# SyncE requests x of block 3 ahead of block 1's store in the output stage

### What is the reference?

```python
x = x + grid_pos_embed(n_lat, x.dtype)[None]          # SEQ 2048, D_MODEL 1024
h_lat = modulate(rms_norm(x, g_mix), sh1, sc1)
ux_l, uy_l, uf_l, ug_l = split_in_cols(h_lat @ w_in)
...                                                   # conv, two gated scans, Fourier mix
y_a = (y_lru * gelu(uy)) @ w_lru_out
y_b = fourier_mix(uf) @ w_f_out
g = sigmoid(ug)
merged = g[..., :D_MODEL] * y_a + g[..., D_MODEL:] * y_b
x = x + gt1 * (merged @ w_out)                        # the output stage
x = x + gt2 * sq_relu_mlp(modulate(rms_norm(x, g_mlp), sh2, sc2), w1, w2)
return rms_norm(x, g_final)
```

### What does the change do?

`load_residual(b)` is the old loop's body without the store. The load of block 3 now stands right behind that of block 2 and in front of `save(1)`. No wait is changed: it still waits for `v_mg` 16, which VectorE reaches at the end of `merge(1)`.

```diff
-        for b in range(4):
+        def load_residual(b):
             if b == 0:
                 e.wait_ge(v_yl, 8)
                 e.dma_start(out=pos2[:], in_=pos_d).then_inc(d_pos2, 16)
...
                 if b == 3:
                     e.wait_ge(v_mg, 16)
                 e.dma_start(out=xp[b][:, 4 * i:4 * i + 4, :], in_=x_d[b][:, 4 * i:4 * i + 4, :]).then_inc(d_xp[b], 16)
-            if b > 0:
-                save(b - 1)
-        save(3)
+
+        load_residual(0)
+        load_residual(1)
+        save(0)
+        load_residual(2)
+        load_residual(3)
+        for b in range(1, 4):
+            save(b)
```

### Where does the old version spend its time?

How to read it: one execution, slowest core, us unless ns; L and a number is a source line. 1 busy time by engine, 2 the same in 40 slices (tenths; PEclk the granted TensorE clock), 3 DMA queues, 4 the chain that set the end, 5 groups by cost and what they waited for, 6 DMA issues and landing times.

```text
span 1068.1 us, 14811 instructions; the slowest of 8 cores (1061.8 to 1068.1 us)
## 1 busy us (share of the span) xinstructions
PE 979.3 (92%) x5070; PEld 470.0 (44%) x5070; DVE 550.2 (52%) x754; ACT 496.7 (47%) x679; POOL 166.1 (16%) x166
## 2 busy tenths in 40 slices
PE   2588798999999889999997999999999999999996
PEld 0234433444444434344443444444444444444685
DVE  5588665677887787634477742124211421223224
ACT  3375464988898898713433453003310331023211
POOL 4101110533552300107314010000000000000000
PEclk9689899999999999999999999999999999999998
DMA  9973012454536323593245989902020102001202
GB/s 227 186 201 76 17 15 41 58 86 70 74 57 97 46 29 46 80 225 136 80 159 101 201 176 161 214 16 79 1 80 1 60 20 79 1 1 79 80 1 80
DMA packets 23098, 91.75 MB, mean 86 GB/s; under 512 B 2545, under 2 KB 7282, under 8 KB 15986
## 3 DMA queue, kind: packets, MB, share of 16 engines
q0 software_dynamic: 12960, 45.09, 27.4%
q1 hardware_dynamic: 10066, 45.71, 12.4%
HBM read 119.11 MB, written 16.78 MB: 127 GB/s over the span
## 4 chain that ended last, share of the span: by engine, by line
PE 77%; DVE 7%; DMA 7%; issue 5%; ACT 2%; POOL 2%; DVEq 0%; SPq 0%; ACTq 0%; POOLq 0%
PE bank L629 21%; PE bank L612 21%; PE bank L529 5%; PE bank L587 5%; PE bank L510 4%; PE bank L557 3%; PE bank L425 3%; DMA wma<-wma 3%; PE bank L495 3%; PE bank L437 2%; PE bank L406 2%; PE bank L574 2%; PE bank L518 2%; DMA xb<-x 1%; DMA wg_s<-wg 1%
## 5 line engine op out<-in xcount | busy, mean ns | idle before, releaser
L629 PE MATMUL bank<-hid,w_s 128*128 128x512 bf16 (+1 forms) x1280 | 222.5, 336 | 0.0
L612 PE MATMUL bank<-hT,w_s 128*128 128x512 bf16 x1024 | 222.3, 379 | 0.0
L629 PEld LDWEIGHTS bank<-hid,w_s 128*128 128x128 bf16 x1280 | 125.2, 98 | 96.7
L612 PEld LDWEIGHTS bank<-hT,w_s 128*128 128x128 bf16 x1024 | 100.2, 98 | 122.2 <-issue 2.3
L910 ACT ACTIVATE hid<-bank 128x512 bf16<-128x512 f32 x128 | 76.4, 597 | 133.3 <-PE bank L612 133.2
L1271 DVE TENSOR_TENSOR hid<-hid 128x512 bf16<-128x512 bf16 x128 | 53.6, 425 | 141.4 <-ACT hid L910 141.3
L1491 POOL TENSOR_SCALAR dg<-identf_s,vecs 128x128 bf16<-128x128 f32 x32 | 74.0, 2323 | 40.2 <-PE bank L437 40.2
L510 PE MATMUL bank<-hT,wg_s 128*128 128x512 bf16 x256 | 61.5, 387 | 4.8 <-ACT g2b L860 3.9
L587 PE MATMUL bank<-mg,wout_s 128*128 128x512 bf16 x256 | 58.2, 387 | 7.0 <-DVE xp L1246 4.4
L557 PE MATMUL bank<-hT,wg_s 128*128 128x512 bf16 x256 | 56.5, 379 | 3.2 <-ACT g L876 1.9
L425 PE MATMUL bank<-hT,wx 128*128 128x512 bf16 x256 | 57.7, 379 | 0.0
(11 more groups left out here) (165 smaller groups left out, 1249.1 us busy)
## 6 DMA issues: line engine op xcount, KB each, us to landing
w_s<-w POOLq DMA_DIRECT2D x16, 1024.0 KB, 29.0
xb<-x SPq DMA_DIRECT2D x8, 1024.0 KB, 12.0
wmb_s<-wmb POOLq DMA_DIRECT2D x16, 512.0 KB, 7.4
xp<-x SPq DMA_DIRECT2D x8, 1024.0 KB, 9.3
x_scr<-xp SPq DMA_DIRECT2D x8, 1024.0 KB, 9.8
wma<-wma POOLq DMA_DIRECT2D x4, 1024.0 KB, 20.4
x2a<-x_scr SPq DMA_DIRECT2D x4, 1024.0 KB, 6.2
x2b<-x_scr SPq DMA_DIRECT2D x4, 1024.0 KB, 8.8
```

Of the source, the lines that this page charges most:

```text
L612: ins = e.matmul(banks[W1B[i % 4]][:], lhsT=w1[:, ff, k, :], rhs=hT[:, b, k, :], start=k == 0, stop=k == 7)
L629: ins = e.matmul(banks[W2B[i % 3]][:, 0:cs.stop - cs.start], lhsT=w2[:, j, f, :], rhs=hid[:, f, cs], start=f == 0, stop=f == 31)
```

### What were the times without the change?

| | before |
|---|---|
| time, median of 3 runs | 1067.65 us (1066.96 to 1076.6) |
| span of the profiled execution, slowest core | 1068.1 us |
| spans of the eight cores | 1061.8 to 1068.1 us |
| PE busy | 979.3 us (92%) |
| DVE busy | 550.2 us (52%) |
| ACT busy | 496.7 us (47%) |
| POOL busy | 166.1 us (16%) |
| chain that ended last | PE 77%, DVE 7%, DMA 7%, issue 5%, ACT 2%, POOL 2% |

### What was predicted before the run?

TensorE was taken to bound the kernel, except where VectorE holds it up between the end of a merge and the residual. Forecast: 1067.65 - 6.2 = 1061.5 us, range 1059.0 to 1066.0.

### Did it help?

Run time went down by 0.58%.

| | before | after |
|---|---|---|
| time, median of 9 runs each | 1069.31 us | 1064.12 us |
| ratio, 95% interval | | 0.9942 (0.9919 to 0.9965) |
| span of the profiled execution, slowest core | 1068.1 us | 1062.8 us |
| PE busy | 979.3 us | 973.6 us |
| DVE busy | 550.2 us | 550.3 us |

The kernel became faster by 0.58%, which is 6.2 us of 1069.31; the interval reaches from 3.7 to 8.7 us. The ratio is taken from the fast runs alone, while the two medians in the table, of all nine runs each, are 5.2 us apart. No chain share tells where the time came from: the answer lies in 20 us of the output stage.

A forecast was written before the change was run, and what follows sets the result against it.

The forecast's parts named there:

- The main cause: Output stage: GpSimd's adds for block 3 coincide with VectorE's normalisations of block 1, 1.7 us each against a 684 ns median.
- Where the time would come from: Output projection after its first seven matmuls: 21.76 us in block 2, 15.54 in block 3, difference 6.2 us.
- Where TensorE waited: Output projection of block 2: TensorE waits for the residual behind VectorE's lengthened normalisations of block 1.
- The part of the clock: Output projection of block 2: 48 matmuls behind the wait run 1.7 us longer, 12.21 against 10.52, within the 6.2.
- When the adds would run: GpSimd's adds for block 3 follow those of block 2, ending at 544 to 550 us, before block 1's first normalisation.
- No loss beside the residual of block 1: Moved adds run beside block 1's residual without loss, as in block 0; its lines' views give at most 754 and 693 ns.
- The forecast danger: Adds slow block 1's residual: fifteen VectorE operations about 1 us longer each, less 2.3 us slack, cost 12.7 us; time 1074.2.
- What follows behind it: After the output stage: weight requests move forward, MLP starts about 6 us sooner, TensorE stays busy, gain is kept.

### Why was the prediction right?

**The main cause.** GpSimd's eight adds of positions for block 3 ran at the same time as VectorE's normalisations of block 1, and both read two operands from SBUF. The normalisations took up to 1.76 us instead of 0.68, TensorE waited behind them, and the output projection of block 2 lasted 21.05 us in the mean of the cores. Requesting x of block 3 ahead of the store lets the adds end before those normalisations begin, and the projection lasts 15.69 us. With only the adds put later and x of block 3 requested as before, it lasted 15.7 us too, and the kernel took 1067.9 us against 1071.4 (ratio 0.9962). With the transfers as changed and only the adds put back, it lasted 21.6 us, and the kernel took 1072.49 us (ratio 1.0014, so nothing was gained).

**Where the time would come from.** The prediction read it from a comparison inside one trace: the projection of block 2 took 21.76 us beside the adds and that of block 3 took 15.54 without them, so 6.2 us. On core 4 block 2 won 21.76 - 15.69 = 6.07 us. That core was among the worse: the mean of the eight is 21.05 - 15.69 = 5.36 us. Measured over nine runs each: ratio 0.9942 (0.9919 to 0.9965), 6.2 us of 1069.31. That this is the forecast 6.2 to the digit is luck: the interval holds everything from 3.7 to 8.7 us, and the medians are 5.2 us apart. The forecast time of 1061.5 us was 2.6 us too low, as it started from 1067.65, the median of three runs, where nine give 1069.31, and as one core's gain stood for all.

**Where TensorE waited.** The prediction named one wait, for the residual behind the normalisations. There were two. On core 4 that wait fell from 3.58 to 0.87 us, the wait for the merge, which the normalisations held up as well, fell from 2.20 to 0.53, and the 48 matmuls behind it took 10.52 us instead of 12.21. These are 2.71, 1.67 and 1.69, together the 6.07 us. The comparison with block 3 held all three, so the sum did not suffer.

**The part of the clock.** 1.7 of the 6.2 us were 48 matmuls that ran longer behind the wait of 3.58 us. In the trace before, the first 17 of them took 5.52 us, 325 ns each, against 219 ns (10.52 over 48) in block 3. The granted clock read 0.50, the level of 1.2 GHz, from 571.5 to 573.0 us, and 1.00, the level of 2.4 GHz, from 574.0; ahead of the fall TensorE had stood idle for 2.20 and 3.58 us. After the change it stands idle for 0.53 and 0.87 us, the granted clock is 1.00 over 550 to 582, and the whole run takes 10.52 us. The page "TensorE: Matmul & The Clock Gate" of the Trainium skill (The HAM clock gate) tells of a gate that sets the clock by how busy TensorE has been. By that rule, the trace agrees: with the waits short the 1.7 us come back. Before the change seven of the eight cores lost clock in this way and one did not, whose waits were 1.35 and 3.35 us. On another core the clock fell to 0.50 behind the first wait, of 2.41 us, and nine matmuls took 3.74 us instead of 2.10. So the length of the one wait behind which the prediction put the 1.7 us does not decide it.

**When the adds would run.** Forecast: between those of block 2 and 544 to 550 us, ahead of the first normalisation. Measured: one run of 16 adds from 527.5 to 547.6 us, with the first normalisation of block 1 at 553.9. On all eight cores the adds ended at least 5.8 us ahead of it.

**No loss beside the residual of block 1.** The prediction expected none when the adds move beside the residual of block 1, and TensorE lost nothing there: its projection of block 1 took 13.98 us before and after, on every core. The reason given was wrong in part, though. The prediction said that the views of the residual's two lines give at most 754 and 693 ns, so that the adds do not disturb them. That was the view of one core. The add of squares (0.68 us undisturbed, two operands from SBUF) took up to 2.81 us on another core of the same execution, and beside the moved adds it took 0.80 to 1.26 us on core 4 and up to 1.89 on others. It cost nothing there since VectorE had some 0.4 us to spare in each step of 1.73 us. The forecast danger, fifteen operations longer by a microsecond each and 1074.2 us, did not come: the residual's other operation, which reads PSUM and one operand from SBUF, stayed at 0.75 us. Such room is not always enough: on core 4 after the change one add of squares in block 0 took 4.41 us beside GpSimd's adds, and the output projection of block 0 took 18.43 us instead of 13.98. The prediction had named block 0 as the place where nothing is lost.

**What follows behind it.** Forecast: the weights come forward with the rest, the MLP starts about 6 us sooner, and the gain is kept. On core 4 the weights were requested at 565.9 instead of 570.0, and the MLP began 5.2 us sooner (606.6 against 611.9). That number agrees by luck: 6.07 us came from block 2, 3.6 us from an output stage that happened to begin earlier, and 4.45 us were lost in block 0. The step itself held, as from the first matmul of the MLP to the end it took 1068.1 - 611.9 = 456.2 us before and 1062.8 - 606.6 = 456.2 after.

**The mechanism.** With the factor of the normalisation in PSUM, and so one operand from SBUF instead of two, the normalisations took 0.67 us in the middle of GpSimd's adds, the adds sped up from 11.85 to 9.50 us, and the kernel took 1066.97 us against 1071.4 (ratio 0.9954). The projection of block 2 took 17.57 us in the mean and not 15.69, as the merge's add, two bf16 operands from SBUF, was now slowed to as much as 1.26 us. The page "SBUF — State Buffer" of the Trainium skill (Who interferes with whom) states that a VectorE instruction with two SBUF inputs contends with a GpSimd instruction that reads SBUF, and that one with at most one SBUF input outside the two-port modes does not. These runs agree with both halves.

### What carries over to other kernels?

GpSimd work that is off the critical path still has a place in time: if it meets VectorE operations with two SBUF operands that TensorE waits for, one or both are slowed, so look at what runs at the same time and not at the sum of waits alone. Two repeated blocks of one stage, one with the meeting and one without, gave the price before anything was run (6.2 us forecast, 6.07 us measured on that core). There are several ways out: start the GpSimd work earlier by an earlier load, start it later by a wait, or give VectorE one of its operands in PSUM; and an operation's slack has to be read on all cores, as the time that one and the same operation took differed from core to core.

### What did the runs show of the hardware that was not expected?

- The same two kinds of operation met with three different outcomes. In block 2 before, the two engines took turns: each normalisation took 1.53 to 1.76 us, and GpSimd's adds about 1.5 us each (11.85 for eight, 8.94 for eight undisturbed). In block 0 before, on core 4, VectorE's adds of squares stayed at 0.68 us and only GpSimd was slowed (19.81 us for sixteen). In block 0 after, on the same core, GpSimd was not slowed at all (17.84 for sixteen) and one add of VectorE took 4.41 us, longer than three of GpSimd's adds at 1.1 us each. The page "SBUF — State Buffer" of the Trainium skill (SBUF: two separate sides) says that whichever of the two starts first gets the shared ports for its whole instruction and the other is blocked. By that rule VectorE's wait would end with the one add in progress; this trace differs, as VectorE stood back for several of GpSimd's instructions in a row. What decides between the three outcomes is not shown.
- An operation with two bf16 operands from SBUF is slowed as well. The merge's add, 0.43 us undisturbed, took up to 1.03 us beside the adds before, and up to 1.26 us with the normalisation's factor in PSUM.
- The length of a single wait does not tell whether TensorE's clock falls. In one execution of the kernel before, it fell on core 1 behind a wait of 2.41 us (granted clock 0.50 from 562.7 to 565.0 us), and on core 3 it stayed at 1.00 behind waits of 1.35 and then 3.35 us.
